# Feed-forward layers: up pieces two chunks ahead of the down pieces instead of three

## The edit

The distance goes from 3 to 2 in two places: in the schedule that all engines follow, and in the host's order of the weights. The order of pieces becomes up 0, up 1, up 2, down 0, up 3, down 1, ..., up 10, down 8, close(9, 10). The four slots of `y` and the closing pair stay.

```diff
-        ffn_h = [Hidden(g, FFN_C, 1, 3, 4, 2) for g in G_FFN]
+        ffn_h = [Hidden(g, FFN_C, 1, 2, 4, 2) for g in G_FFN]
...
         hidden(lambda c: [(w, np.concatenate([s * f + u * P + np.arange(P) for s in range(2)]))
-                          for u in (2 * c, 2 * c + 1)], a["ffn_w_down_2"][n], FFN_C, 1, 3)
+                          for u in (2 * c, 2 * c + 1)], a["ffn_w_down_2"][n], FFN_C, 1, 2)
```

## The program it belongs to

```python
FFN_DIM = 2816
def conv_ffn(h, w_up, conv_w, conv_b, w_down):
    u = h @ w_up                                   # 1024 -> 2 x 2816
    up = jnp.pad(u, ((0, 0), (CONV_WIDTH - 1, 0), (0, 0)))
    u = conv_b + up[:, 0:S] * conv_w[0]
    for j in range(1, CONV_WIDTH):                 # causal convolution over 3 tokens
        u = u + up[:, j:j + S] * conv_w[j]
    gate, val = jnp.split(u, 2, axis=-1)
    return (jax.nn.silu(gate) * val) @ w_down      # 2816 -> 1024

hn = rmsnorm(x, norm_ffn[layer])
x = x + conv_ffn(hn, ffn_w_up[layer], ffn_conv_w[layer], ffn_conv_b[layer], ffn_w_down[layer])
```

## Baseline

| | before |
|---|---|
| time, median of 3 | 1328.27 us |
| the profiled execution's own time | 1327.78 us |
| its span | 1326.1 us |
| TensorE busy | 1312.4 us (99%) |
| VectorE busy | 969.2 us (73%) |
| ScalarE busy | 751.3 us (57%) |
| granted TensorE clock, mean | 0.999 |
| HBM traffic over the span | 174 GB/s |
| TensorE in the chain of waits that ended last | 86% |

### One profiled run, no edit

One profiled execution on the slowest core, in us unless ns is written; L12 is line 12 of the kernel. 1 busy time (PEld: TensorE's weight loads), 2 busy tenths in 40 slices (PEclk: granted clock), 3 DMA queues, 4 the chain that ended last, 5 costly groups with the idle time before them and its releaser, 6 DMA issues.

```text
span 1326.1 us, 20799 instructions
## 1 busy us (share of the span) xinstructions
PE 1312.4 (99%) x7581; PEld 1127.9 (85%) x7581; DVE 969.2 (73%) x1503; ACT 751.3 (57%) x1210; POOL 123.7 (9%) x123
## 2 busy tenths in 40 slices
PE   9999999999999999999999999999999999999998
PEld 8987888889988888888889878888889877888886
DVE  5767765657746657665668768998878985899885
ACT  6645554546345545454566347666657756776663
POOL 0101000002500100000001310000003234000000
PEclk9999999999999999999999999999999999999999
DMA  7545656565653474656545345566546422456661
GB/s 258 190 131 194 233 176 211 170 212 165 194 191 127 157 225 152 222 170 214 171 156 203 128 161 172 186 203 192 190 153 208 146 78 65 158 173 211 195 191 58
DMA packets 64023, 231.62 MB, mean 175 GB/s; under 512 B 7104, under 2 KB 7360, under 8 KB 63936
## 3 DMA queue, kind: packets, MB, share of 16 engines
q1 hardware_dynamic: 62208, 224.42, 52.0%
q10 hardware_dynamic: 1728, 6.00, 1.3%
HBM read 229.34 MB, written 1.05 MB: 174 GB/s over the span
## 4 chain that ended last, share of the span: by engine, by line
PE 86%; DVE 9%; ACT 3%; issue 1%; DMA 0%; POOLq 0%; POOL 0%; SPq 0%; DVEq 0%
PE ps L580 18%; PE ps L633 17%; PE ps L582 17%; PE ps L581 17%; PE ps L641 9%; DVE w_lo L1835 3%; PE ps L1004 1%; DVE x_both L1855 1%; ACT w_hi L1305 1%; PE ps L1196 1%; PE ps L552 1%; PE ps L1165 1%; DVE arena L2002 1%; DVE arena L2007 1%; PE ps L1178 1%
## 5 line engine op out<-in xcount | busy, mean ns | idle before, releaser
L1835 DVE TENSOR_TENSOR w_lo<-ring,w_hi 128x1024 fp32r<-128x1024 f32 x423 | 517.4, 1255 | 131.4 <-ACT w_hi L1305 131.1
L1305 ACT ACTIVATE w_hi<-ring 128x1024 fp32r<-128x1024 f32 x423 | 432.1, 1054 | 182.3 <-PE ps L582 151.3
L633 PE MATMUL ps<-x_both,w_hi 128*128 128x512 f32 x1216 | 293.6, 392 | 1.7 <-DVE arena L1989 1.2
L633 PEld LDWEIGHTS ps<-x_both,w_hi 128*128 128x128 f32 x1216 | 223.4, 188 | 48.2 <-DVE arena L1989 2.0
L580 PE MATMUL ps<-w_hi,y_hi 128*128 128x512 f32 x560 | 220.3, 393 | 0.4 <-DVE y_lo L1887 0.4
L581 PE MATMUL ps<-w_lo,y_hi 128*128 128x512 f32 x560 | 218.3, 390 | 0.0
L582 PE MATMUL ps<-w_hi,y_lo 128*128 128x512 f32 x560 | 218.1, 389 | 0.0
L641 PEld LDWEIGHTS ps<-x_both,w_lo 128*128 128x128 f32 x1216 | 157.5, 191 | 7.0
L641 PE MATMUL ps<-x_both,w_lo 128*128 128x256 f32 x1216 | 159.6, 282 | 0.0
L582 PEld LDWEIGHTS ps<-w_hi,y_lo 128*128 128x128 f32 x560 | 105.1, 188 | 22.3
L580 PEld LDWEIGHTS ps<-w_hi,y_hi 128*128 128x128 f32 x560 | 105.3, 188 | 22.0 <-issue 0.8
(11 more groups left out here) (242 smaller groups left out, 1521.9 us busy)
## 6 DMA issues: line engine op xcount, KB each, us to landing
ring<-ws SPq DMA_DIRECT2D x424, 512.0 KB, 4.8
tab<-tables ACTq DMA_DIRECT2D x3, 572.0 KB, 5.9
rowg<-rows ACTq DMA_DIRECT2D x3, 512.0 KB, 6.5
h<-x SPq DMA_DIRECT2D x4, 256.0 KB, 6.1
out<-arena SPq DMA_DIRECT2D x4, 256.0 KB, 2.2
arena<-decay ACTq DMA_DIRECT2D x1, 768.0 KB, 10.6
sm<-small ACTq DMA_DIRECT2D x1, 642.0 KB, 4.8
arena<-narrow ACTq DMA_DIRECT2D x1, 512.0 KB, 6.8
```

Source lines behind the costliest of these rows:

```text
L633: mm(ps[:, b + j, :], w_hi[:, s, c:c + P], x_both[:, k, :, :], start=k == 0, stop=False, skip_group_check=True)
L1305: A(w_hi[:, q // 2 % RING, c:c + HALF], ring[:, q % RAW, :], ACT.Copy).then_inc(hi_ready, 1)
L1835: V.tensor_tensor(w_lo[:, g % RING, v], ring[:, q % RAW, :], w_hi[:, g % RING, v].bitcast(F32), ALU.subtract).then_inc(lo_ready, 1)
```

## On the chip

The kernel now needs 0.52% more time.

| | before | after |
|---|---|---|
| time, median | 1328.23 us (6 runs) | 1335.02 us (6 runs, 1334.18 to 1336.00) |
| ratio to before | | 1.0052, 95% interval 1.0041 to 1.0062 |
| the profiled execution's own time | 1327.78 us | 1335.71 us |
| its span | 1326.1 us | 1334.0 us |
| TensorE busy | 1312.4 us | 1315.1 us |

The kernel is slower by 0.52%, 6.8 us. The six runs lie in two groups: 1334.2, 1334.3 and 1334.5 us with a mean granted clock of 0.998, and 1335.6, 1335.7 and 1336.0 us with 0.996. The profiled execution is one of the second group.

The account below looks back on a forecast made before the run. TensorE was taken to bound the kernel where the change acts; 6.5 us of gaps at the layers' ends minus 2.2 us gained at their starts gave +4.3 us, so 1332.5 us, between 1330.7 and 1334.9.

Parts of the forecast that it names:

- The gap at each layer's end: Before the closing pair, one down piece (5.5 us) covers the last unit's 8.9 us: idle 3.5 and 3.0 us, together +6.5 us.
- The gain at each layer's start: A down piece after the sixth up piece comes before VectorE's lag builds up: 1.1 us gained a layer, 2.2 us in both.
- 6.5 − 2.2 = +4.3 us: Both feed-forward layers: gaps at the ends minus gains at the starts, nothing changed in between, TensorE full there; +4.3 us.
- The way to the other side: VectorE and ScalarE finish the last unit within 5.5 us, both gaps vanish: 1326.1 us; called unlikely, over 0.2% faster given 0.03.

Follow-up runs that it names:

- the kernel with the half-filled gaps: The changed kernel with 7 (first feed-forward layer) and 6 (second) extra matmuls before TensorE's wait for the last unit; 1332.74 us, 1.0034 of before.

## Looking back

### Why the prediction missed its range

The prediction said 1332.5 us, between 1330.7 and 1334.9; measured were 1335.02 us. The direction was right, and so were the gaps at the layers' ends and the gain at their starts; a term was missing from the sum.

The words used here: a feed-forward layer has 22 units of its hidden values, each made by an up piece on TensorE and then finished on VectorE and ScalarE; a down piece multiplies two finished units on, and the last two down pieces are done together as the closing pair, which waits until all 22 units are there.

**The gap at each layer's end: right in place and size.** The claim was that one down piece (5.5 us) no longer covers the last unit's 8.9 us on VectorE and ScalarE, so that TensorE stands 3.5 us in the first layer and 3.0 us in the second. From the end of the down piece (its start plus 5.45 us) to the closing pair's first matmul it is 971.43 − 967.89 = 3.5 us and 1314.89 − 1311.91 = 3.0 us; the trace books 3.36 and 2.80 us of that as idle. The second layer's last unit was ready 0.5 us sooner than the first layer's (8.4 us against 8.9 us behind its up piece), because no weight half is left to split there, as claimed. The wait for the last unit's `y_lo` is to blame and nothing else in the new order: with that one wait split, so that the last unit is asked for only 4.1 us into the closing pair, the kernel took 1325.95 us, 9.1 us less than the changed one.

**The gain at each layer's start: right.** The claim was that VectorE lags behind when eight up pieces come in a row, and that a down piece after the sixth gives back about 1.1 us a layer, 2.2 us in both. The four waits of 0.30 us for VectorE among these pieces are gone. With the new order only at the start of each layer the kernel took 1325.89 us against 1328.15 us before, 2.3 us less, and with that one wait split 2.2 us less.

**The sum "6.5 − 2.2 = +4.3 us": this step failed.** It priced the gaps as lost time alone and put the matmuls behind them at nothing, without a reason, as if they ran as before. They did not. In the changed kernel the granted clock was 1.00 ahead of the first gap and 0.50, the lower of the two levels, 1.2 GHz, in the 3.2 us behind it; eight matmuls started 0.43 us apart instead of 0.23 us. The second layer had such a stretch too. The page "TensorE: Matmul & The Clock Gate" of the Trainium skill, section "Part 1: The HAM clock gate", names these two levels, 1.2 GHz by default and after idling and 2.4 GHz under sustained work. The trace agrees: 1.00 ahead of the gap, 0.50 behind it. Each fall cost 1.5 to 1.6 us on top of the gap that caused it, 3.1 us together. So a layer's end cost about 3.5 + 1.5 = 5.0 us and 3.0 + 1.6 = 4.6 us, and the sum is 5.0 + 4.6 − 2.2 = 7.4 us; the profiled execution's own time rose by 7.9 us. Of the 0.5 us between them, 0.2 us lie ahead of the feed-forward layers (the first layer's third up piece starts at 807.41 us instead of 807.22 us), and 0.2 us are the first matmul behind each gap, which gave way to the next 0.1 us later than others, in the kernel with the half-filled gaps too.

The proof is the filled gap: with 14 and 12 useless matmuls in the idle time of the two layers' ends and everything else as changed, the clock stayed at 1.00 and the kernel took 1332.57 us, which is what a sum without the clock gives (1332.5 us). The rest up to the 1335.7 us of the slower group is the clock.

**The spread.** Before, six runs lay within 0.8 us; the changed kernel's lie 1334.2 to 1334.5 and 1335.6 to 1336.0 us, with mean granted clocks of 0.998 and 0.996. The distance of the groups, 1.4 us, and of the lower one from the filled kernel, 1.7 us, are each about the price of one fall. So in half of the runs probably only one of the two gaps let the clock fall. Only a run of the upper group has a trace here, so neither this nor which gap was spared is shown. The same section of the Trainium skill says that the point at which the clock changes varies from run to run, because the monitor behind it does not start afresh with the kernel. A spread of this kind fits that; no run here shows its cause.

**The way to the other side** that the prediction named, the last unit finished within 5.5 us, did not come: the unit took 8.9 us as before in the first layer, and 8.4 us in the second (1306.46 to 1314.83). The way that did exist in the other direction, a clock that falls, was not named and had no share in the range. That was the error in the bounds: 1334.9 us as an upper end left 2.4 us for everything unforeseen, and this one effect was worth 3.1 us.

The main cause of the measured outcome, then: one wait at each feed-forward layer's end, for the last unit's result, is covered by one down piece instead of two. It costs 6.5 us of standing still and 3.1 us of halved clock behind it in the slower half of the runs, 1.7 us in the faster half, against 2.2 us gained at the layers' starts: 7.4 and 6.0 us, around the 6.8 us by which the median rose.

### What to carry to other kernels

A pipeline's distance has two ends: a shorter one fills sooner, but at its end fewer pieces cover the last unit's latency, so compare that latency with the work that is left and ask which wait needs all of it. Here the best of both was to be had by changing the distance only at the start, or by waiting for each unit where it is read. Where a change opens a gap of some microseconds on a TensorE that never paused, look at the granted clock behind it as well as at the gap, and allow for it in the range.

### What the runs showed of the hardware

- Gaps of 3.36 and 2.80 us before dense matmuls were followed by a granted clock of 0.50 for eight or so matmuls of 512 columns in the profiled execution; gaps of 1.76 and 1.44 us at the same places were not, in the trace and by the times of all six runs (1332.4 to 1333.1 us).
- The fall need not come at once: behind the second gap (2.80 us) the matmuls ran at full pace from 1314.89 to about 1315.9 us, and only then 0.43 us apart. Who looks only at the first matmul behind a gap misses it.
- The first matmul behind any of these gaps, short ones too, took about 0.1 us longer to give way to the next (971.69 to 972.03, 0.34 us behind a gap of 1.76 us, against 0.23 us).
